# Attention heads in pairs on the two halves of the TensorE array, with merged VectorE operations

**Trace summary.** How to read it: one execution, slowest core, us unless ns; L and a number is a source line. 1 busy time by engine, 2 the same in 40 slices (tenths; PEclk the granted TensorE clock), 3 DMA queues, 4 the chain that set the end, 5 groups by cost and what they waited for, 6 DMA issues and landing times.

```text
span 1498.0 us, 18951 instructions
## 1 busy us (share of the span) xinstructions
PE 1457.8 (97%) x6784; PEld 1199.9 (80%) x6784; DVE 1141.6 (76%) x887; ACT 987.7 (66%) x886; POOL 71.0 (5%) x92
## 2 busy tenths in 40 slices
PE   6999999999999899999999999999999999999996
PEld 5877788887886787888888888888888888888885
DVE  3576545445657669889888888888888888888996
ACT  4576434434557557777777777777777777777775
POOL 2010200000010001000000000000000000001020
PEclk9999999999999889999999999999999999999998
DMA  9723985555450459999999999999999999999992
GB/s 279 281 85 126 367 261 196 182 183 196 148 197 30 143 202 374 400 392 393 381 378 393 377 368 397 385 359 394 388 376 377 396 368 374 392 374 370 394 399 113
DMA packets 192628, 456.32 MB, mean 305 GB/s; under 512 B 7584, under 2 KB 11328, under 8 KB 192576
## 3 DMA queue, kind: packets, MB, share of 16 engines
q1 hardware_dynamic: 185344, 429.91, 78.9%
q0 software_dynamic: 7232, 25.74, 5.0%
HBM read 440.03 MB, written 15.60 MB: 304 GB/s over the span
## 4 chain that ended last, share of the span: by engine, by line
PE 95%; DVE 2%; issue 1%; ACT 1%; DMA 1%; SPq 0%; DVEq 0%; ACTq 0%
PE ps L315 29%; PE ps L317 29%; PE ps L316 29%; PE ps L1596 2%; PE ps L1418 1%; PE ps L1429 1%; PE ps L1406 1%; DMA raw<-in_w_in 1%; DVE w_lo L306 1%; PE ps L1405 1%; PE ps L1419 0%; PE ps L1548 0%; PE ps L1494 0%; PE ps L1557 0%; ACT w_hi L299 0%
## 5 line engine op out<-in xcount | busy, mean ns | idle before, releaser
L306 DVE TENSOR_TENSOR w_lo<-raw,w_hi 128x2048 fp32r<-128x2048 f32 x410 | 931.0, 2279 | 268.5 <-ACT w_hi L299 267.7
L299 ACT ACTIVATE w_hi<-raw 128x2048 fp32r<-128x2048 f32 x410 | 782.3, 1908 | 422.7 <-PE ps L317 408.0
L315 PE MATMUL ps<-w_hi,xT_hi 128*128 128x512 f32 (+1 forms) x1344 | 524.7, 390 | 6.1 <-DVE w_lo L306 6.1
L317 PE MATMUL ps<-w_hi,xT_lo 128*128 128x512 f32 (+1 forms) x1344 | 520.4, 387 | 0.0
L316 PE MATMUL ps<-w_lo,xT_hi 128*128 128x512 f32 (+1 forms) x1344 | 520.0, 387 | 0.0
L315 PEld LDWEIGHTS ps<-w_hi,xT_hi 128*128 128x128 f32 x1344 | 252.8, 188 | 57.8 <-issue 5.1
L317 PEld LDWEIGHTS ps<-w_hi,xT_lo 128*128 128x128 f32 x1344 | 252.7, 188 | 51.9
L316 PEld LDWEIGHTS ps<-w_lo,xT_hi 128*128 128x128 f32 x1344 | 253.0, 188 | 49.9
L315 PE MATMUL ps<-w_hi,uT_hi 128*128 128x512 f32 (+1 forms) x600 | 233.8, 390 | 2.2 <-DVE uT_lo L1061 1.6
L317 PE MATMUL ps<-w_hi,uT_lo 128*128 128x512 f32 (+1 forms) x600 | 232.4, 387 | 0.0
L316 PE MATMUL ps<-w_lo,uT_hi 128*128 128x512 f32 (+1 forms) x600 | 232.2, 387 | 0.0
(11 more groups left out here) (177 smaller groups left out, 664.2 us busy)
## 6 DMA issues: line engine op xcount, KB each, us to landing
raw<-in_moe_w SPq DMA_DIRECT2D x336, 1024.0 KB, 7.8
raw<-in_dense_w SPq DMA_DIRECT2D x42, 1024.0 KB, 5.0
raw<-in_w_in SPq DMA_DIRECT2D x16, 1024.0 KB, 9.1
raw<-in_w_out SPq DMA_DIRECT2D x8, 1024.0 KB, 5.2
rows_dram<-v_mla POOLq DMA_DIRECT2D x8, 1024.0 KB, 16.8
k_mla<-rows_dram POOLq DMA_DIRECT2D x7, 512.0 KB, 6.6
rows_dram<-v_mla POOLq DMA_DIRECT2D x7, 512.0 KB, 6.9
raw<-in_w_uq SPq DMA_DIRECT2D x4, 576.0 KB, 6.6
```

The costliest lines, as they stand in the source:

```text
L299: nc.scalar.activation(w_hi[:, n % HI, 0:w], raw[:, n % RAW, 0:w], ACT.Copy).then_inc(hi_ready, 1)
L306: nc.vector.tensor_tensor(w_lo[:, n % LO, 0:w], raw[:, n % RAW, 0:w], w_hi[:, n % HI, 0:w].bitcast(F32), ALU.subtract).then_inc(lo_ready, 1)
L315: nc.tensor.matmul(out_ap, x_hi, y_hi, start=start, stop=False)
L317: return nc.tensor.matmul(out_ap, x_lo, y_hi, start=False, stop=stop)
```

**Old kernel.**

| what | before |
|---|---|
| median of three runs | 1504.25 us (1496.58 to 1507.54) |
| profiled execution | 1499.76 us, span 1498.0 us |
| PE / DVE / ACT busy | 97% / 76% / 66% of the span |
| chain that ended last, PE's share | 95% |
| PE, DVE, ACT busy in 100 to 120 us | 20.00, 16.28, 16.96 us |
| PE, DVE, ACT busy in 460 to 480 us | 20.00, 15.33, 15.62 us |
| granted clock in 80 to 120 / 440 to 460 / 460 to 480 us | 1.00 / 0.87 / 0.96 |
| ACT copy of one head's transposed probabilities (L701) | 490 ns |

**Reference program.**

```python
for i in range(2):
    h = rms_norm(x, attn_norm[i])
    c_q, c_kv, k_r, q_b, k_b, v_b = split(h @ w_in[i])
    a = mla_attention(...)     # 8 heads, 64 + 32 dimensions, mask by chunks of 64
    b = chunk_attention(...)   # 8 heads, 64 dimensions, added relative bias
    # in both: s = q k^T * scale + (mask or bias);  p = softmax(s);  o = p v
    x = x + concatenate([a, b], -1) @ w_out[i]
    h = rms_norm(x, ffn_norm[i])
    x = x + (swiglu(h, ...) if i == 0 else moe_swiglu(h, ...))
return rms_norm(x, final_norm)
```

**Change tried.** A step of the pipeline now handles two heads, so a layer has eight steps instead of 16. Score and output products of a pair are issued alternately on the two halves of the array (latent-attention scores, with 96 rows, on the whole of it). VectorE's score addition, maxima, reciprocals and normalization each cover both heads in one operation; normalization becomes a multiplication of two tensors, with the reciprocals broadcast. The copy of the transposed probabilities goes from ScalarE to VectorE, one operation for both heads. Exponentials stay one per head and token block. Score banks and transposed probabilities are single buffers of a pair, where there were two of a head. The w_out tiles come in another order, so that two tiles need only chunk attention and are multiplied in the last four steps; the weight preparation of two tiles moves into the steps. The transposes of the updated x move from between the last two tiles to the middle of the last one. The values of latent attention are copied in two parts, the first released earlier.

```diff
-HEAD_STEPS = 2 * HEADS
-TURNS = HEADS // 2 + HEADS
-W_OUT_ORDER = [(0, 1), (0, 0), (1, 0), (1, 1)]
+PAIRS = HEADS
+DVE_NORMS = PAIRS
+CA_PAIRS = HEADS // 2
+TURNS = CA_PAIRS + HEADS
+W_OUT_ORDER = [(0, 1), (1, 1), (0, 0), (1, 0)]
...
-        s_sb = sb("s_sb", [P, 3, SCORES])
+        s_sb = sb("s_sb", [P, 4, SCORES])
         pT = sb("pT", [P, 2, SCORES])
-        rot = sb("rot", [P, 4, P])
-        neg_max = sb("neg_max", [P, 3, TB])
-        p_sum = sb("p_sum", [P, 3, TB])
-        p_inv = sb("p_inv", [P, 3, TB])
+        neg_max = sb("neg_max", [P, 3, 2, TB])
+        p_sum = sb("p_sum", [P, 3, 2, TB])
+        p_inv = sb("p_inv", [P, 3, 2, TB])
...
+        rot = [xn[:, i // 2, HEADS * QK_MLA + P * (i % 2):HEADS * QK_MLA + P * (i % 2 + 1)] for i in range(4)]
+        s_pair = [s_sb[:, 0:2, :], s_sb[:, 2:4, :], z[:, :, 0:SCORES]]
...
+        def first_head(s):
+            return 2 * (s % CA_PAIRS)
+        def turns_of(layer, s):
+            if s < CA_PAIRS:
+                return [TURNS * layer + s]
+            first = TURNS * layer + CA_PAIRS + first_head(s)
+            return [first, first + 1]
+        def pairs_through(turn):
             layer, g = divmod(turn, TURNS)
-            return HEAD_STEPS * layer + (2 * g + 2 if g < HEADS // 2 else g + HEADS // 2 + 1)
+            return PAIRS * layer + (g + 1 if g < CA_PAIRS else CA_PAIRS + (g - CA_PAIRS) // 2 + 1)
+        blocks_of_row = ((0, P), (P, SCORES))
...
-                    if g == 0 and layer == 1:
-                        act.wait_ge(zeros_out, 16 * EXPERTS)
+                    if g == 0:
+                        if layer == 1:
+                            act.wait_ge(zeros_out, 16 * EXPERTS)
+                        act.wait_ge(kv_half, layer + 1)
+                    else:
+                        multiplied(act, n0 + 2 * N_IN + 3)
...
+                def output_hi(s):
+                    i = PAIRS * layer + s
+                    act.wait_ge(o_done, i + 1)
+                    nc.scalar.activation(xT_hi[:, s, :], bank(6 + i % 2, SEQ), ACT.Copy).then_inc(o_hi, 1)
+                def qk_copy(s):
+                    d = P if s < CA_PAIRS else QK_MLA
+                    for g in turns_of(layer, s):
                         act.wait_ge(qk_done, g + 1)
                         if g >= 2:
-                            act.wait_ge(sc_done, heads_through(g - 2))
-                        d = P if s < HEADS else QK_MLA
+                            act.wait_ge(sc_done, pairs_through(g - 2))
                         nc.scalar.activation(qkT[0:d, g % 2, :], ps[0:d, g % 2, :], ACT.Copy).then_inc(qk_out, 1)
-                    if 2 <= s < HEAD_STEPS + 2:
-                        j = i - 2
-                        act.wait_ge(max_done, j + 1)
-                        for b, (a, c) in enumerate(((0, P), (P, SCORES))):
-                            ins = nc.scalar.activation(s_sb[:, j % 3, a:c], s_sb[:, j % 3, a:c], ACT.Exp,
-                                                       bias=neg_max[:, j % 3, b:b + 1], accum_out=p_sum[:, j % 3, b:b + 1])
-                        ins.then_inc(exp_done, 1)
-                    if s == 3:
-                        multiplied(act, n0 + 2 * N_IN + 3)
-                        kv_copy(0)
-                    if s == 4:
-                        kv_copy(1)
-                    if 3 <= s < HEAD_STEPS + 3:
-                        j = i - 3
-                        act.wait_ge(pT_done, j + 1)
-                        if j >= 2:
-                            act.wait_ge(o_done, j - 1)
-                        nc.scalar.activation(pT[:, j % 2, :], bank(4 + j % 2, SCORES), ACT.Copy).then_inc(pT_out, 1)
+                def exponentials(s):
+                    i = PAIRS * layer + s
+                    act.wait_ge(max_done, i + 1)
+                    for head in range(2):
+                        for b, (a, c) in enumerate(blocks_of_row):
+                            p = s_pair[i % 3][:, head, a:c]
+                            ins = nc.scalar.activation(p, p, ACT.Exp, bias=neg_max[:, i % 3, head, b:b + 1],
+                                                       accum_out=p_sum[:, i % 3, head, b:b + 1])
+                    ins.then_inc(exp_done, 1)
+                def pair_step(s):
                     if s >= 4:
-                        j = i - 4
-                        ca, h = HEAD_ORDER[s - 4]
-                        if h % 2:
-                            act.wait_ge(o_done, j + 1)
-                            nc.scalar.activation(xT_hi[:, (HEADS * ca + h) // 2, :], bank(6 + j // 2 % 2, SEQ), ACT.Copy).then_inc(o_hi, 1)
+                        output_hi(s - 4)
+                    if s < PAIRS:
+                        qk_copy(s)
+                    if 1 <= s < PAIRS + 1:
+                        exponentials(s - 1)
...
-                for s in range(3, HEAD_STEPS + 4):
-                    head_step(s)
+                kv_copy(0)
+                kv_copy(1)
+                for s in range(3, PAIRS + 4):
+                    pair_step(s)
+                    if s == 5:
+                        round_hi(act, n)
+                    if s == 10:
+                        round_hi(act, n + 1)
                 next_norm = k_norm + 1
-                for j in range(3):
-                    round_hi(act, n + j)
+                round_hi(act, n + 2)
...
+                def scaled(s):
+                    i = PAIRS * layer + s
+                    h = first_head(s)
+                    dve.wait_ge(sc_done, i + 1)
+                    if i >= 3:
+                        dve.wait_ge(pT_done, i - 2)
+                    if i % 3 == 2:
+                        dve.wait_ge(lt_done, 3 * (layer + 1))
+                    ca = s < CA_PAIRS
+                    added = bias[:, h:h + 2, :] if ca else bass.AP(mask.tensor, mask.offset, [mask.ap[0], [0, 2], [1, SCORES]])
+                    nc.vector.scalar_tensor_tensor(s_pair[i % 3], ps[:, 2:4, 0:SCORES], (HD if ca else QK_MLA) ** -0.5,
+                                                   added, ALU.mult, ALU.add).then_inc(sc_out, 1)
+                    dve.wait_ge(sc_out, i + 1)
+                    for b, (a, c) in enumerate(blocks_of_row):
+                        ins = nc.vector.tensor_reduce(neg_max[:, i % 3, :, b], s_pair[i % 3][:, :, a:c], AX.X, ALU.max, negate=True)
+                    ins.then_inc(max_done, 1)
+                def inverted(s):
+                    i = PAIRS * layer + s
+                    dve.wait_ge(exp_done, i + 1)
+                    nc.vector.reciprocal(p_inv[:, i % 3, :, :], p_sum[:, i % 3, :, :]).then_inc(p_inverted, 1)
+                    if s < DVE_NORMS:
+                        dve.wait_ge(p_inverted, i + 1)
+                        for b, (a, c) in enumerate(blocks_of_row):
+                            p = s_pair[i % 3][:, :, a:c]
+                            inv = p_inv[:, i % 3, :, b:b + 1].to_broadcast([P, 2, c - a])
+                            ins = nc.vector.tensor_tensor(p, p, inv, ALU.mult)
                         ins.then_inc(p_ready, 1)
+                def probabilities_out(s):
+                    i = PAIRS * layer + s
+                    dve.wait_ge(pT_done, i + 1)
+                    if i:
+                        dve.wait_ge(o_done, i)
+                    nc.vector.tensor_copy(pT[:, :, :], ps[:, 4:6, 0:SCORES]).then_inc(pT_out, 1)
+                def output_lo(s):
+                    i = PAIRS * layer + s
+                    dve.wait_ge(o_hi, i + 1)
+                    nc.vector.tensor_tensor(xT_lo[:, s, :], bank(6 + i % 2, SEQ), xT_hi[:, s, :].bitcast(F32),
+                                            ALU.subtract).then_inc(o_lo, 1)
+                def pair_step(s):
+                    if 1 <= s < PAIRS + 1:
+                        scaled(s - 1)
+                    if 2 <= s < PAIRS + 2:
+                        inverted(s - 2)
                     if s >= 4:
+                        output_lo(s - 4)
+                    if 3 <= s < PAIRS + 3:
+                        probabilities_out(s - 3)
...
-                for s in range(3, HEAD_STEPS + 4):
-                    head_step(s)
+                for s in range(3, PAIRS + 4):
+                    pair_step(s)
+                    if s == 5:
+                        split_lo(dve, n)
+                    if s == 10:
+                        split_lo(dve, n + 1)
                 k_norm = 2 * layer + 1
-                split_lo(dve, n)
-                split_lo(dve, n + 1)
-                multiplied(dve, n - 1)
+                split_lo(dve, n + 2)
+                multiplied(dve, n)
                 update(k_norm, 0)
-                split_lo(dve, n + 2)
                 split_lo(dve, n + 3)
...
+                def scores(s):
+                    i = PAIRS * layer + s
+                    turns = turns_of(layer, s)
+                    pe.wait_ge(qk_out, turns[-1] + 1)
+                    if i:
+                        pe.wait_ge(sc_out, i)
```

(172 more changed lines are left out.)

**Effect.** Change in run time: +0.43%.

The changed kernel takes 1508.47 us (median of 20 runs, 1506.2 to 1510.76) against 1502.03 us (1494.61 to 1508.61) of the kernel before, run beside it: ratio 1.0043, 95% interval 1.0029 to 1.0058. It is slower by 0.4%. The profiled execution took 1507.91 us.

A forecast was written before the change was run, and what follows sets the result against it. The prediction took VectorE to bind the head stage at about 4.5 us per pair; about 5 us won per layer at its end, less 2 to 4 us of waits, gave 2 to 6 us off 1504: 1500 us, range 1490 to 1511.

The forecast's parts named there:

- 2 to 6 us won: Whole kernel: 1 to 3 us won per layer, 2 to 6 us in all of 1504.
- it also receives a 2.5 us weight remainder in the middle: Head stage: VectorE, already the stage's limit at about 4.5 us per pair, also takes a 2.5 us weight remainder.
- The sum: Per layer: about 5 us won at the stage's end, 2 to 4 us back as waits, 1 to 3 us net.
- VectorE would bind the pairs: Head stage: pairing relieves TensorE but not VectorE, whose operations count about 4.5 us per pair, so VectorE limits the stage.
- nearly its old period: Head stage: a pair takes about 4.5 us on VectorE, against 4.7 us for two heads before on TensorE.
- the array halves work together: TensorE: if both halves run together, a pair saves one head's output products, in chunk attention its score products too.
- 0.7 to 1.4: TensorE: work saved per pair by the array halves running together, roughly 0.7 to 1.4 us.
- The gain of the second w_out tile: Tail of the heads: 24 products, 5.4 us, run where TensorE would wait; about 5 us won per layer.
- later residual update: After the third w_out tile: about 5 us less TensorE work to hide behind, 2 to 4 us per layer back as waits.
- the way to the other side: Latent-attention pairs: lower TensorE clock makes about 4 us up to 8; half of eight pairs so, nothing won, about 1518 us.
- the idle third: Head stage: TensorE, relieved by pairing, would be idle a third of the stage and so be granted a lower clock.

**Why the prediction was wrong.**

The forecast was 1500 us, between 1490 and 1511, with 2 to 6 us won. The time lay in the range, but the kernel became 6.4 us slower (1502.03 to 1508.47 us): the direction was missed.

- **Main cause: weight preparation in the chain of the pairs.** Per layer four weight tiles of w_out are prepared, each by a rounding on ScalarE (1.9 us) and then a remainder on VectorE (2.3 us), among the softmax steps; two of them were behind the heads before the change. A head's softmax also goes to and fro between these two in-order engines, and with pairs its stations are longer (a score addition of 956 ns instead of 553, four exponentials instead of two). The preparation in the middle of the pairs therefore cost its two durations one after the other, and not only VectorE's share: the two pairs around it took 12.74 us instead of 8.63, in each layer, and 12.75 us also with TensorE's clock kept up in layer 0. With three of the four preparations of a layer put in other places, and all else of the change kept, the kernel took 1488.94 us, 19.5 us less than the changed kernel and 0.74% less than the kernel before (0.49 to 0.98%).
- **The step that failed first** was "it also receives a 2.5 us weight remainder in the middle", taken as an addition to VectorE's load. Measured, that one preparation cost 4.1 us in a layer, for rounding and remainder in series, and TensorE waited 2.4 us for the score banks in one piece. The clock then fell, and the next pair took 5.6 us at the lower clock, where it takes 4.25 us at the full one. With this preparation alone put three steps later, where it still cost 1.5 us in a layer, the kernel took 1498.95 us, 9.5 us less.
- **The sum left out the start of the stage.** From the last key and value product to the first output product it took 8.16 us instead of 4.38, and the former itself came 1.92 us later, behind a 1.4 us wait for copies of the queries which stood behind a rounding on ScalarE. That is 5.7 us in layer 0, as much as the whole loss there, where gains and losses behind it about cancel. The two preparations of these first steps stood at the same places before the change. When their places were changed too, the 8.16 us became 5.36, and the time fell from 1498.95 to 1488.94 us.
- **That VectorE would bind the pairs held, but its load was misread on both sides.** The prediction added up 4.5 us for a pair and about as much for two heads before, and so took VectorE as nearly full before and the pairs as passing at "nearly its old period". Measured, a pair passed in 4.25 to 4.38 us where no preparation lay between, with VectorE busy for 98% of the stretch. Before, VectorE was busy for 16.28 of 20 us, so for about 3.8 of the 4.7 us of two heads. The durations of its operations overlap (two maxima of 420 and 676 ns take 1.01 us together), so their sum is too large. The 0.3 to 0.5 us that a pair gains are missing from the forecast. The Trainium skill, "VectorE: DVE Perf Modes", section "The perf-mode tier table (the rule you actually need)", states that a scaling by a scalar in fp32 from SBUF can run at twice the rate of an operation on two tensors. This trace agrees: the 128 columns between the two shapes of the old scaling cost 60 ns (287 and 347 ns), the 256 columns between the two shapes of the new product 259 ns or more (425 and 684 ns). So the normalization of two heads fell only from 1.27 us (twice 287 + 347 ns) to 1.11 us (425 + 684 ns).
- **That the array halves work together held.** The two heads' output products of 256 columns take 0.48 us from start to the next group (101.21 to 101.69 us), as one head's did (110.42 to 110.91 us). But TensorE was still busy for 4.11 us of an undisturbed pair: 0.6 us less than for two heads before, and not 0.7 to 1.4.
- **The gain of the second w_out tile was mis-sized.** For multiplying it among the last steps of the pairs, the prediction counted "about 5 us" won in a layer and "2 to 4 us" given back by the later residual update. The balance was about zero: with the old order put back the kernel took 1506.46 us, not more than the changed one. In layer 0 the end of the stage cost 2.1 us more, 1.7 of it a wait for the transposed activations.
- **The clock was named as the way to the other side, and it came in part, by another road.** The prediction feared that TensorE, idle for a third of the stage, would be granted a lower clock and bind again. The granted clock did fall, to 0.67 and 0.66 in two stretches of layer 0, after TensorE had waited 1.2, 1.3 and 2.0 us, and later 2.4 us. In two of the eight pairs of a layer it then did bind: they took 6.24 and 5.61 us in layer 0, with TensorE busy for 6.24 and 5.58 us and VectorE for only 4.23. At the full clock such pairs took 4.26 and 4.25 us. But the idle third did not come: in undisturbed pairs TensorE was busy for 16.45 of 17.27 us, at a clock of 1.00. With three of the preparations moved, the waits of 1.2, 1.3 and 2.4 us were gone, and that of 2.0 us became 1.9. The changed kernel with constant transposes in its waits took 1503.44 us, 5.0 us less, with a clock of 1.00 in the pairs of layer 0 and still 0.73 in a stretch of layer 1; so the clock cost about 5 us or more. The Trainium skill, "TensorE: Matmul & The Clock Gate", section "HAM oscillation — how this bites in real kernels", advises, for thin products whose groups wait for transfers, to order the loop so that TensorE stays warm, which is at the higher clock. Here the waits are for other engines; that filling them won 5.0 us agrees with it.

What stays open: how much of the 9.5 us of the single later preparation is due to its place. The two profiled executions differ by 10.9 us (1506.1 and 1495.2 us of span). Of these, 3.1 us lie in the first interval between pairs of the two layers (6.24 and 6.59 us against 4.26 and 5.44), which ends before the preparation that was moved. There the waits ahead were nearly the same, the longest 2.04 us in both, and only the granted clock differed. Why it fell in one and less or not at all in the other is not shown.

**What to carry to other kernels.**

When two engines hand a chain to and fro, work put into both of their queues between two links is paid in series, one engine after the other (4.1 us here, for 1.9 and 2.3), and the engine behind them idles meanwhile: put such work where the chain has ended, or where one of the two has slack. A coarser pipeline can make an old placement dear: the preparations in the first steps had not moved, and the start of the stage still became longer. So look at these tasks again whenever the grain changes. If no engine is full in a stage, look for the link of the chain that stands in the wrong place before counting any engine's load.

**What the runs showed of the hardware.**

The granted clock did not follow from the waits alone. TensorE waited 2.04 us ahead of the first output product in layer 0 both in the changed kernel and in a run in which one weight preparation was moved three steps later; in 90 to 100 us, the clock was 0.67 in the first and 1.00 in the second. The stretch in the second run:

```profile
90.00:100.00 10.00, 6.46 (x52) 4.61 (x51) 9.80 (x18) 6.17 (x22) 0.00 (x0) 1.00 0.31 107
```

At the lower of the two levels, 1.2 GHz, with a granted clock of 0.50, the output products of 256 columns took 0.91 us from start to the next group (94.97 to 95.88 us, changed kernel) instead of 0.48 us.
